# The second mixer's products with the sampled states, in two parts with two projection pieces between them

**Profile.** One profiled execution on the slowest core, in us unless ns is written; L12 is line 12 of the kernel. 1 busy time (PEld: TensorE's weight loads), 2 busy tenths in 40 slices (PEclk: granted clock), 3 DMA queues, 4 the chain that ended last, 5 costly groups with the idle time before them and its releaser, 6 DMA issues.

```text
span 1120.4 us, 23102 instructions
## 1 busy us (share of the span) xinstructions
PE 1097.7 (98%) x8920; PEld 886.8 (79%) x8920; DVE 696.3 (62%) x1577; ACT 353.1 (32%) x809; POOL 133.5 (12%) x223
## 2 busy tenths in 40 slices
PE   7999999999999999999999999999899999999998
PEld 5778787767777798889977778777677778888997
DVE  4675647666766646467556674667667665463856
ACT  1242222422333264310323332233223432534013
POOL 0211402020130000000001123120202111000000
PEclk9999999999999999999999999999999999999999
DMA  8733136521432775453356321545124338544431
GB/s 266 226 113 119 33 111 201 129 79 39 86 118 77 210 267 151 151 170 127 103 159 180 113 87 54 183 145 126 40 83 109 87 97 281 185 142 161 141 114 43
DMA packets 162456, 148.57 MB, mean 133 GB/s; under 512 B 41641, under 2 KB 144655, under 8 KB 162157
## 3 DMA queue, kind: packets, MB, share of 16 engines
q1 hardware_dynamic: 156692, 135.40, 40.2%
q0 software_dynamic: 3104, 8.39, 2.3%
q10 hardware_dynamic: 2552, 3.32, 0.9%
HBM read 135.42 MB, written 11.07 MB: 131 GB/s over the span
## 4 chain that ended last, share of the span: by engine, by line
PE 92%; DVE 3%; ACT 1%; issue 1%; DMA 1%; SPq 1%; DVEq 0%; ACTq 0%
PE psum L1297 48%; PE psum L1338 10%; PE psum L1359 7%; PE psum L1225 5%; PE psum L1549 2%; PE psum L1566 2%; PE psum L1413 1%; PE psum L1424 1%; PE psum L1685 1%; PE psum L1951 1%; PE psum L1900 1%; DMA arena<-in_cache_k 1%; PE psum L1769 1%; PE psum L1930 1%; PE psum L1576 1%
## 5 line engine op out<-in xcount | busy, mean ns | idle before, releaser
L1297 PE MATMUL psum<-x_b,ring 128*128 128x288 f32 x928 | 242.8, 411 | 0.0
L1297 PE MATMUL psum<-x_a,ring 128*128 128x288 f32 x928 | 242.8, 411 | 0.0
L1297 PEld LDWEIGHTS psum<-x_b,ring 128*128 128x128 f32 x928 | 170.1, 190 | 48.5 <-issue 6.2
L1297 PEld LDWEIGHTS psum<-x_a,ring 128*128 128x128 f32 x928 | 170.1, 190 | 48.5 <-issue 6.2
L2036 ACT ACTIVATE arena<-psum 128x512 f32<-128x512 f32 (+7 forms) x181 | 78.2, 452 | 172.2 <-PE psum L1225 62.2
L1297 PE MATMUL psum<-z,ring 128*128 128x288 f32 (+1 forms) x384 | 83.5, 368 | 0.0
L1297 PEld LDWEIGHTS psum<-z,ring 128*128 128x128 f32 x384 | 62.3, 190 | 12.8 <-issue 2.3
L2036 ACT ACTIVATE arena<-arena 128x256 f32<-128x256 f32 (+9 forms) x102 | 44.5, 464 | 62.5 <-DVE arena L3300 28.3
L1225 PE MATMUL psum<-consts,arena 128*128 128x128 f32 (+2 forms) x362 | 53.6, 279 | 7.4 <-DMA arena<-in_x_prompt 4.9
L1225 PEld LDWEIGHTS psum<-consts,arena 128*128 128x128 f32 (+2 forms) x362 | 42.6, 144 | 17.7 <-issue 6.3
L2036 ACT ACTIVATE triangles<-psum 128x512 f32<-128x512 f32 (+2 forms) x48 | 24.7, 515 | 76.0 <-PE psum L1549 57.0
(11 more groups left out here) (479 smaller groups left out, 1987.3 us busy)
## 6 DMA issues: line engine op xcount, KB each, us to landing
ring<-in_w_in SPq DMA_DIRECT2D x72, 1024.0 KB, 5.4
ring<-in_w_branch SPq DMA_DIRECT2D x12, 1024.0 KB, 5.5
arena<-in_cache_k SPq DMA_DIRECT2D x32, 256.0 KB, 3.1
arena<-in_cache_v SPq DMA_DIRECT2D x32, 256.0 KB, 3.6
ring<-in_w_out SPq DMA_DIRECT2D x8, 1024.0 KB, 5.2
ring<-in_w_pg SPq DMA_DIRECT2D x8, 1024.0 KB, 5.2
arena<-in_state_dn SPq DMA_DIRECT2D x8, 512.0 KB, 6.8
out_dn_sample<-arena POOLq DMA_DIRECT2D x8, 512.0 KB, 6.6
```

The lines of the kernel that those rows point to most:

```text
L1297: ins = mm(out[:, 0:n], lhs, rhs(k), start=k == 0, stop=k == k_tiles - 1)
```

**Starting point.**

| | before |
|---|---|
| median of 3 runs | 1124.42 us |
| the profiled execution: its own time | 1122.23 us |
| its span in the trace | 1120.4 us |
| TensorE matmuls (PE) | 1097.7 us, 98% of the span |
| TensorE weight loads (PEld) | 886.8 us, 79% |
| VectorE (DVE) | 696.3 us, 62% |
| ScalarE (ACT) | 353.1 us, 32% |
| GpSimd (POOL) | 133.5 us, 12% |
| chain that ended last | PE 92%, DVE 3%, ACT 1%, issue 1%, DMA 1% |
| granted TensorE clock | 0.998 |

**Reference program.**

```python
def rwkv7_scan(r, logw, k, v, a, b, s0):
    def step(S, inp):
        rt, wt, kt, vt, at, bt = inp
        sa = jnp.einsum('bhvk,bhk->bhv', S, at)
        S = S * jnp.exp(wt)[:, :, None, :] + sa[..., None] * bt[:, :, None, :] + vt[..., None] * kt[:, :, None, :]
        return S, jnp.einsum('bhvk,bhk->bhv', S, rt)
...
    proj = h @ lp['w_in']
...
    y_b, rw_s_new = rwkv7_scan(r_h, heads(logw), k_h, v_h, -kk, kk * a_h, rw_s)
```

**Change tried.**

`bs_s0` gets an argument: part 0 multiplies the states of sequences 0 to 3, part 1 those of 4 to 7, and the signal is given behind part 1. Both stand where the single step stood, behind the first products of level 4. In `FILL` part 1 gets two pieces of projection before it. They are taken from those that stood before the first products of level 5: there group 0 had 3 pieces and has 1, group 1 had 4 and has 2. Nothing else is moved, and no work is added but the waits that part 1 repeats. With two groups and two layers there are four such places.

```diff
--- before.py
+++ after.py
@@ -243,7 +243,7 @@
     "square_sums": {"norm": (1, None), "a_l2": (1, None), "b_kk": (1, None), "b_bonus": (1, None),
                 "a_spread": (1, None), "b_spread": (1, None), "c_rope": (1, None)},
     "squares": {"x_in": (2, None), "x_out": (lambda st: (0, 1, 2, 2, 2, 2, 2, 3)[OUT_ORDER.index(st[2])], lambda st: st[1] + 1 < DEPTH), "a_sq": (1, None), "b_kk": (1, None), "c_sq": (1, None)},
-    "start_read": {"as_s0": (1, None), "bs_s0": (1, None)},
+    "start_read": {"as_s0": (1, None), "bs_s0": (1, lambda st: st[3] == 1)},
     "tail_rows": {"a_convout": (1, None)},
     "tails": {"a_convout": (1, None), "b_tails": (1, None)},
     "tri_t0": {"tri": (1, None), "as_pairs": (1, None), "bs_pairs": (1, None)},
@@ -418,7 +418,7 @@
             add("b_keys", g, t)
         add("bs_nat", g)
         both_tiles(1 + g, {1: [("bs_scale", g)], 2: [("bs_pairs", g)], 3: [("bs_in", g), ("bs_sq", g)],
-                           4: [("bs_s0", g), ("bs_inv", g), ("bs_w", g)], 5: [("bs_u", g), ("bs_y", g)],
+                           4: [("bs_s0", g, 0), ("bs_s0", g, 1), ("bs_inv", g), ("bs_w", g)], 5: [("bs_u", g), ("bs_y", g)],
                            6: [("b_norm1", g, 2), ("b_norm2", g, 2)]})
         add("b_u", g, 0)
         add("b_norm3", g, 2)
@@ -582,11 +582,11 @@
 
 FILL = [25, 0, 11, 0, 1, 28, 0, 1, 2, 2, 17, 0, 0, 8, 6, 1, 4, 23, 0, 4, 0, 3, 16, 4, 0, 1, 0, 2, 4, 0, 0, 3, 0, 3, 0,
         3, 0, 0, 0, 2, 1, 3, 0, 5, 0, 2, 3, 1, 2, 0, 8, 0, 0, 0, 3, 0, 1, 1, 5, 2, 0, 0, 5, 1, 0, 0, 7, 0, 53, 7, 21,
-        2, 10, 0, 4, 0, 0, 2, 2, 0, 5, 0, 0, 2, 3, 0, 5, 1, 0, 1, 1, 0, 0, 3, 0, 1, 0, 3, 0, 0, 0, 0, 3, 0, 2, 0, 0,
-        0, 1, 0, 0, 2, 0, 0, 0, 5, 0, 0, 0, 0, 2, 3, 0, 0, 0, 0, 5, 4, 0, 4, 0, 1, 0, 7, 1, 1, 0, 0, 0, 6, 1, 2, 0, 5,
-        0, 0, 2, 0, 5, 3, 1, 0, 1, 2, 0, 1, 2, 0, 0, 2, 2, 1, 0, 0, 0, 4, 0, 2, 1, 0, 0, 2, 0, 0, 2, 0, 0, 0, 5, 0, 0,
-        7, 0, 0, 1, 0, 0, 0, 0, 9, 0, 13, 1, 2, 1, 0, 6, 5, 0, 11, 0, 16, 14, 0, 0, 6, 1, 0, 8, 6, 1, 10, 2, 4, 2, 5,
-        0, 7, 6, 3, 0, 1, 0, 1, 0, 4, 6, 3, 0, 6, 0, 4, 2, 3, 0, 9, 3, 6, 2, 4, 1, 0, 1, 13, 2, 10, 5, 2, 2]
+        2, 10, 0, 4, 0, 0, 2, 2, 0, 5, 0, 0, 2, 3, 0, 5, 1, 0, 1, 1, 0, 0, 3, 0, 1, 0, 3, 0, 2, 0, 0, 0, 1, 0, 2, 0,
+        0, 0, 1, 0, 0, 2, 0, 0, 0, 5, 0, 0, 0, 0, 2, 3, 0, 0, 0, 0, 5, 4, 0, 4, 0, 1, 0, 7, 1, 1, 0, 0, 0, 6, 1, 2, 0,
+        5, 0, 0, 2, 0, 5, 3, 1, 0, 1, 2, 0, 1, 2, 0, 0, 2, 2, 1, 2, 0, 0, 0, 2, 0, 2, 1, 0, 0, 2, 0, 0, 2, 0, 0, 0, 5,
+        0, 0, 7, 0, 0, 1, 0, 0, 0, 0, 9, 0, 13, 1, 2, 1, 0, 6, 5, 0, 11, 0, 16, 14, 0, 0, 6, 1, 0, 8, 6, 1, 10, 2, 4,
+        2, 5, 0, 7, 6, 3, 0, 1, 0, 1, 0, 4, 6, 3, 0, 6, 0, 4, 2, 3, 0, 9, 3, 6, 2, 4, 1, 0, 1, 13, 2, 10, 5, 2, 2]
 
 
 
@@ -1728,18 +1728,19 @@
                 pe.wait_ge(S.sem("tri_iup"), S.count("tri_iup"))
                 mm(M[4][:, 256:384], BST1, BSQ, start=True, stop=True).then_inc(S.sem("tri_zt"), 1)
 
-            def bs_s0(l, g):
+            def bs_s0(l, g, i):
                 pe.wait_ge(S.sem("bs_turned"), S.count("bs_turned"))
                 pe.wait_ge(S.sem("bs_spread"), S.count("bs_spread"))
                 pe.wait_ge(S.sem("nat_s"), S.count("nat_s"))
                 pe.wait_ge(S.sem("b_nats"), S.count("b_nats"))
-                for s in range(NSEQ):
+                for s in range(4 * i, 4 * i + 4):
                     for pr in range(2):
                         for hh in range(2):
                             r, o = rows_of(hh), rows_of(half_of(hh, pr))
                             ins = mm(M[2 + pr][o, 0:64], own_rows(pr, s)[r], BSK[r, pr, s, :], start=s == 0, stop=s == NSEQ - 1,
                                      skip_group_check=True)
-                ins.then_inc(S.sem("start_read"), 1)
+                if i == 1:
+                    ins.then_inc(S.sem("start_read"), 1)
 
             def bs_w(l, g):
                 pe.wait_ge(S.sem("nat_s"), S.count("nat_s"))
```

**Forecast.** TensorE was taken to bound the kernel, its matmuls busy 98% of the span. The terms -2.2 + 2.2 + 2.2 = +2.2 us gave 1126.6 us, shaded to 1126.2 us (0.16% slower), range 1122.8 to 1129.5 us.

**After the run.** The kernel needs nearly the same time, 0.23% more.

The kernel is slower by about a quarter of a per cent. With eleven runs each, the median went from 1124.76 us to 1126.93 us; the ratio of the times is 1.0023 (95% interval 1.0013 to 1.0033), and 0.0023 of 1124.76 us is 2.6 us.

The account below looks back on a forecast made before the run.

Parts of the forecast that it names:

- The terms: Three sums over both layers: -2.2 us from group 0's breaks, +2.2 us waiting in group 0, +2.2 us waiting in group 1.
- The shading of 0.4 us: Forecast lowered from 1126.6 to 1126.2 us, since group 0's breaks in the state products might vanish whole, another 1.2 us.
- The opening claim: Whole kernel: TensorE's matmuls are busy 98% of the span, so only idle time removed or made there changes the time.
- In group 1 the slack is only 0.03 us, so the 1.1 us become a wait, +2.2 us in two layers.: Behind level 4, group 1: if VectorE's chain is as long, bs_y waits +2.2 us in two layers, with no break to fill.
- In group 0 the gain of 2.2 us from the breaks is eaten by 2.2 us of waiting.: Group 0, two layers: each state-product break shrinks 1.1 us, but TensorE waits 1.1 us longer behind level 4.
- The strongest way to the other side: Breaks vanish whole (-3.5 us), group 1 costs only 0.5 us a layer: 1124.1 us, or 1122.3 us with a later break saved.

**Why the prediction was right.**

The forecast was 1126.2 us, 0.16% slower, within 1122.8 to 1129.5 us; measured were 1126.93 us and +0.23%. The main cause of the loss: in the recurrence of the second mixer, behind the fourth of its six levels, the time to the products called bs_y is set by VectorE's chain (an update, six transposes, one operand), not by TensorE. Two projection pieces that TensorE did there at no cost were moved ahead, where they cost their own time, and TensorE waits in their place: at bs_y's products 3.4 us instead of 0.6 us. That it is this chain was shown by shortening it. With two of its six transposes done later, those waits were gone, and the kernel with the moved pieces took 1123.31 us, 1.1 us less than the kernel before beside it; without the moved pieces the shorter chain gave 1122.68 us.

The mechanism was right. That the size came out so near is in part luck. The terms add up to +2.2 us before the shading, the medians differ by 2.2 us, but the four places lost 3.25 us in the two traces, and the interval of the ratio runs from 1.5 to 3.7 us. The shading of 0.4 us for breaks that vanish had nothing in the result to answer to. The opening claim, that the time changes only by idle time on TensorE, doesn't fit the profile's own count: at the four places idle time rose by 1.6 us and busy time by 1.65 us, so idle time alone shows half of the loss.

- **"In group 1 the slack is only 0.03 us, so the 1.1 us become a wait, +2.2 us in two layers."** Right, and a little too small: +1.31 and +1.30 us. That the chain is as long in group 1 was an assumption; the trace of the kernel before shows it, with VectorE done at 326.18 us and the products at 326.25 us. The stretch from level 4 to bs_y kept its length with two pieces less in it (4.05 us, before 4.06), and TensorE waited 0.80 us there; the two pieces took 1.17 us where they were put. The rest is that the 64 state products in two parts take 1.19 us instead of 1.04. With pieces moved in group 1 alone the kernel took 1127.0 us against 1123.75 us, so this group carries most of the loss.
- **"In group 0 the gain of 2.2 us from the breaks is eaten by 2.2 us of waiting."** Right in kind. Net, the two places lost 0.11 and 0.53 us instead of nothing. The wait at bs_y grew from 0.29 to 0.91 us. The break in the state products of 1.81 us shrank by 1.22 us, but the one of 1.65 us by 0.55 us only. So the breaks gave back 1.8 us, not 2.2: mis-sized is the assumption that each gives back the length of the pieces.
- **The strongest way to the other side, breaks that vanish whole and a short chain in group 1,** did not come: breaks of 0.59 and 1.10 us stayed, and the stretch that the chain sets was as long in group 1 (4.05 us) as in group 0 (4.04 us).
- **That the split costs nothing by itself** was assumed without a word. It holds in the time: with the two parts and no piece moved the kernel took 1124.02 us against 1123.75 us. In the trace the parts cost 0.15 and 0.26 us in group 1 of the two layers.
- **Whether the pieces interrupt the burst or stand ahead of it** was not weighed. For the loss it doesn't matter: with the pieces ahead of a whole burst TensorE waited the same 3.4 us at bs_y. That kernel took 1127.51 us against 1123.75 us; seven of its twelve executions had a granted clock of 0.998 or more and took 1125.86 us in the middle, 2.1 us more than the kernel before; its four places lost 2.2 us. Why the clock was 0.991 or 0.992 in the other five, which took 1132 us and more, is open.

**What to carry to other kernels.**

Filler work (here pieces of projection put between a mixer's steps) is free only where another engine's chain sets the length of the stretch; before moving a piece out of one, measure that stretch from the event that starts the chain to the product that ends it, and compare its slack with the piece. A break that such a piece would fill elsewhere pays once, and the stretch that it left takes the same time back. Where the wait is for a chain, look first for links that its consumer doesn't need: putting off two transposes gained more here than any placing of the pieces.

**What the runs showed of the hardware.**

- TensorE broke off inside a burst of very short matmuls with nothing in the profile to wait for, 1.81 and 1.65 us before the change, after 42 and 38 of 64 records. Two pieces of 1.17 us ahead of the whole burst left breaks of 0.21 and 0.23 us, so they gave back 1.4 to 1.6 us, more than their own length; between the parts they left 0.59 and 1.10 us. Even the same placing gave different lengths: with the two parts and the two pieces between them, the first break was 0.59, 0.32 and 0.32 us in three kernels. That late instructions are the cause was only argued: no run touched their supply.
- Going from 64 x 64 products to projection and back has a small price of its own: two pieces took 1.17 us from start to start between such products, four 2.13 us. Worked out from these two, as an estimate, a piece costs 0.48 us and the change 0.21 us, so two pieces taken out of a group of four save less than they cost alone elsewhere.
- Four extra pieces a layer, taken from where projection runs alone, made the kernel 35 us slower. One wait of 2.68 us was followed to a step on ScalarE and VectorE that came earlier with them; the rest wasn't.
- The granted TensorE clock fell for a few us in one trace: with the state products in two parts and no piece moved it was 0.52 (so nearly all at 1.2 GHz) for 3.3 us, from 1.8 us behind the end of a break of 1.65 us, and the place took 9.65 us instead of 8.47 us. The kernel before has the same break, and its clock stayed at 1.00 behind it.
- VectorE's update of the inverse, 128 x 512 in float32, took 0.69 us in every trace. The Trainium skill (VectorE: DVE Perf Modes, The TRN2 errata) gives 691 ns for a float32 addition of 512 elements; this trace agrees, for a subtraction with one operand in PSUM.
